# State steps of an SSD group: results of odd steps in other banks, and the growth product in a place of its own

**Profiler page.** One profiled execution on the slowest core, in us unless ns is written; L12 is line 12 of the kernel. 1 busy time (PEld: TensorE's weight loads), 2 busy tenths in 40 slices (PEclk: granted clock), 3 DMA queues, 4 the chain that ended last, 5 costly groups with the idle time before them and its releaser, 6 DMA issues.

```text
span 2833.4 us, 39304 instructions
## 1 busy us (share of the span) xinstructions
PE 2713.7 (96%) x16595; PEld 2125.1 (75%) x16595; DVE 922.8 (33%) x1751; ACT 406.7 (14%) x806; POOL 314.8 (11%) x200
## 2 busy tenths in 40 slices
PE   8999999999999999999999989999999999999998
PEld 5666565689999999999998865656555665655687
DVE  3444353547776444544430021111110111100312
ACT  2212120212222000000011110000000000000412
POOL 0000000245556000200010000000000000000000
PEclk9999999999999999999999989999999999999999
DMA  5644354333443333333345339999999999999631
GB/s 150 197 140 130 115 147 126 93 97 97 127 127 92 117 119 119 119 119 119 116 129 219 106 154 390 432 430 427 429 430 425 432 426 425 425 421 428 235 119 45
DMA packets 228076, 637.17 MB, mean 225 GB/s; under 512 B 10316, under 2 KB 199268, under 8 KB 208164
## 3 DMA queue, kind: packets, MB, share of 16 engines
q1 hardware_dynamic: 213840, 605.18, 56.0%
q0 software_dynamic: 10864, 27.57, 3.2%
q10 hardware_dynamic: 3274, 3.01, 0.3%
HBM read 616.18 MB, written 30.04 MB: 228 GB/s over the span
## 4 chain that ended last, share of the span: by engine, by line
PE 85%; DMA 10%; DVE 3%; issue 1%; ACT 1%; DVEq 0%; SPq 0%; POOL 0%; ACTq 0%; POOLq 0%
PE bank L1663 31%; PE bank L1565 14%; PE bank L1834 13%; DMA arena<-in_w_exp_up_dram 10%; PE bank L1798 6%; PE bank L1761 6%; PE bank L1911 6%; PE bank L1853 4%; PE bank L1628 0%; DVE arena L1153 0%; DVE arena L1370 0%; PE bank L1517 0%; PE bank L1716 0%; PE bank L1715 0%; DMA arena<-expert_rows 0%
## 5 line engine op out<-in xcount | busy, mean ns | idle before, releaser
L1663 PEld LDWEIGHTS bank<-arena 128*128 128x128 f32 x5376 | 877.3, 190 | 11.7 <-issue 7.2
L1663 PE MATMUL bank<-arena 128*128 128x192 f32 x5376 | 879.9, 327 | 5.9 <-issue 5.3
L1834 PE MATMUL bank<-arena 128*64 128x256 f32 x4096 | 469.0, 390 | 53.7 <-DMA arena<-in_w_exp_up_dram 33.7
L1834 PEld LDWEIGHTS bank<-arena 128*64 128x64 f32 x4096 | 304.9, 141 | 218.7 <-DMA arena<-in_w_exp_up_dram 40.5
L1565 PE MATMUL bank<-arena 128*128 128x384 f32 x1248 | 407.4, 489 | 0.0
L1565 PEld LDWEIGHTS bank<-arena 128*128 128x128 f32 x1248 | 237.5, 191 | 168.0 <-issue 6.0
L1853 PE MATMUL bank<-arena 128*64 128x512 f32 x1024 | 226.8, 595 | 11.6 <-DVE arena L1411 11.6
L630 POOL TENSOR_TENSOR arena<-arena 128x1024 f32<-128x1024 f32 x72 | 192.1, 2669 | 155.1 <-DMA arena<-in_w_in_dram 141.2
L1798 PEld LDWEIGHTS bank<-arena 128*128 128x128 f32 x1536 | 177.6, 194 | 22.6 <-issue 22.6
L1798 PE MATMUL bank<-arena 128*128 128x128 f32 x1536 | 184.7, 279 | 4.6 <-DVEq L1388 4.6
L1405 DVE TENSOR_TENSOR arena<-arena,bank 128x256 f32<-128x256 f32 x32 | 13.5, 421 | 524.0 <-PE bank L1834 524.0
(11 more groups left out here) (342 smaller groups left out, 1668.4 us busy)
## 6 DMA issues: line engine op xcount, KB each, us to landing
arena<-in_w_exp_up_dram SPq DMA_DIRECT2D x32, 4096.0 KB, 19.6
arena<-in_w_exp_down_dram SPq DMA_DIRECT2D x32, 4096.0 KB, 18.8
arena<-in_w_in_dram SPq DMA_DIRECT2D x48, 2048.0 KB, 8.3
arena<-in_w_exp_gate_dram SPq DMA_DIRECT2D x16, 4096.0 KB, 27.6
arena<-in_w_exp_gate_dram SPq DMA_DIRECT2D x32, 2048.0 KB, 24.1
arena<-in_w_out_m_dram SPq DMA_DIRECT2D x8, 2048.0 KB, 8.3
arena<-in_w_out_r_dram SPq DMA_DIRECT2D x8, 2048.0 KB, 8.6
arena<-in_w_o_dram SPq DMA_DIRECT2D x8, 2048.0 KB, 9.2
```

Source lines behind the costliest of these rows:

```text
L1663: last = mm(bank, stationary[:, k, :], moving[:, k, :], start=(k == 0), stop=(k == HK - 1))
L1834: last = mm(banks[2 * x + i][h * SLOTS:(h + 1) * SLOTS, 0:FF // 2], xe[:, k, x * SLOTS:(x + 1) * SLOTS], wk[:, h * (FF // 2):(h + 1) * (FF ...
```

**Old kernel.**

| | before |
|---|---|
| time, median of 3 | 2830.19 us (2829.67 to 2833.12) |
| profiled execution: time, span | 2834.89 us, 2833.4 us |
| TensorE matmul busy | 2713.7 us (96%) |
| vector engine busy | 922.8 us (33%) |
| ScalarE, GpSimd busy | 406.7 us (14%), 314.8 us (11%) |
| mean granted TensorE clock | 0.986 of full speed |
| stretch 400 to 422 us (steps of group 2): TensorE, vector engine busy, clock | 20.32 us, 15.84 us, 0.99 |
| stretch 532 to 561 us (steps of group 3): TensorE, vector engine busy, clock | 25.50 us, 20.73 us, 0.82 |
| chain that ended last, 1st group's steps and on | projections from 158.39, 289.95 and 421.94 us; next stage from 560.40 us, then a pause of 5.30 us at 571.00 us |

**Task.**

```python
cb = jnp.einsum('bclgn,bcsgn->bclsg', cc, bc)
y_diag = jnp.einsum('bclsg,bclsgh,bcsghp->bclghp', cb, decay_in, xdt)
chunk_states = jnp.einsum('bcsgn,bcsgh,bcsghp->bcghpn', bc, decay_out, xdt)
def step(h, inp):
    dec, st = inp
    return dec[..., None, None] * h + st, h
...
y_off = jnp.einsum('bclgn,bcghpn,bclgh->bclghp', cc, h_prev, jnp.exp(a_cum))
y = (y_diag + y_off)
...
y_ssm = y_ssm + lp['d_skip'].astype(f32)[:, None] * xs.astype(f32)
y_ssm = _rms_norm(y_ssm.reshape(b, L, SSM_INNER) * jax.nn.silu(z.astype(f32)), lp['g_ssm'])
```

**Modification.** The carried product and the product within chunks of steps 1 and 3 go to banks 0 and 1 (the projections' banks), those of steps 0 and 2 stay in banks 4 and 5. The product of growth and carried results goes to the convolution's buffer `acc[0]` and no longer over the growth, so that the decays are read from the growth itself. TensorE's waits change with the banks: a step's products wait for the reading of the step before the last, and the next group's projections wait for the reading of step 3. The load of the next group's decays and growth waits for the last state update too.

```diff
-SSD_LINKS, LRU_LINKS = 50, 23
+SSD_LINKS, LRU_LINKS = 42, 23
...
-        dec = rh.take(NSEQ)
...
+        def carry_bank(j):
+
+            return 4 if j % 2 == 0 else 0
+
...
                 sp.wait_ge(y_mm, 4 * g + 1)
+                sp.wait_ge(hn_done, 4 * g + 1)
                 sp.dma_start(decay, acum_d[ds(g * HPG, HPG), :].partition_broadcast(128)).then_inc(cum_loaded, 16)
...
                     yt, gr = ytmp[j % 2], growth[:, j, :]
                     dve.wait_ge(y_mm, 4 * g + j + 2)
-                    link(V.tensor_copy(dec, gr[:, SEQ + SLEN - 1:T:SLEN]))
-                    link(TT(gr[:, 128:T], gr[:, 128:T], banks[4][:, 128:T], ALU.mult))
-                    op = STT(yt, xsT[:, j, :], dskip[:, ds(4 * g + j, 1)], banks[5][:, 0:T], ALU.mult, ALU.add)
+                    carried = acc[0][:, 128:T]
+                    TT(carried, gr[:, 128:T], banks[carry_bank(j)][:, 128:T], ALU.mult)
+                    op = STT(yt, xsT[:, j, :], dskip[:, ds(4 * g + j, 1)], banks[carry_bank(j) + 1][:, 0:T], ALU.mult, ALU.add)
                     op.then_inc(y_free, 1)
                     dve.wait_ge(y_free, 4 * g + j + 2)
-                    link(TT(yt[:, 128:T], yt[:, 128:T], gr[:, 128:T], ALU.add))
+                    link(TT(yt[:, 128:T], yt[:, 128:T], carried, ALU.add))
                     TT(yt, yt, Y[:, 4 * g + j, :], ALU.mult).then_inc(y_done, 1)
 
                     hb = h0[j]
                     dve.wait_ge(st_mm, 4 * g + j + 1)
-                    link(TT(hb, hb, spread(dec, NST), ALU.mult))
+                    link(TT(hb, hb, spread(gr[:, SEQ + SLEN - 1:T:SLEN], NST), ALU.mult))
...
                     for c in range(2):
                         pe.wait_ge(proj_free, 10 * g + m + c + 1)
+                        if m == 0 and not isinstance(g, int):
+                            pe.wait_ge(y_free, g * 4 + 1)
...
                 def within_chunks(j):
-                    pe.wait_ge(y_free, 4 * g + j + 1)
+                    if j:
+                        pe.wait_ge(y_free, 4 * g + j)
+                    if j == 1:
+                        pe.wait_ge(proj_free, 10 * g + 12)
                     for t in range(NT):
                         for h in range(2):
-                            mm(banks[5][h * 64:h * 64 + 64, t * 128:(t + 1) * 128],
+                            mm(banks[carry_bank(j) + 1][h * 64:h * 64 + 64, t * 128:(t + 1) * 128],
...
-                    mm(banks[4][:, 128:256], hT0[:, j * 128:(j + 1) * 128], CT[:, 128:256], start=True, stop=True)
+                    mm(banks[carry_bank(j)][:, 128:256], hT0[:, j * 128:(j + 1) * 128], CT[:, 128:256], start=True, stop=True)
...
-                        last = mm(banks[4][:, s], h0T[:, b, :], CT[:, s], start=True, stop=True)
+                        last = mm(banks[carry_bank(j)][:, s], h0T[:, b, :], CT[:, s], start=True, stop=True)
...
                 elif bank_of[v, n] < 2:
                     pe.wait_ge(proj_free, 42)
+                    pe.wait_ge(y_free, KC + 1)
```

**Estimate beforehand.** TensorE, 96% busy, was taken to bound the kernel, with gains only where it idles or slows around the state steps. Boundaries 2.7 us plus last group 2.0 us gave 4.7 us less: 2825.4 us, range 2820.5 to 2829.2.

**Outcome.** Run time stayed within half a per cent, down by 0.16%.

The kernel took 2828.11 us (median of 20 runs, 2824.14 to 2831.79) against 2831.95 us before (20 runs, 2829.5 to 2837.18): a ratio of 0.9984, 95% interval 0.9977 to 0.9990, so 4.5 us less by the ratio (3.84 us by the medians), with 2.8 to 6.5 us in the interval.

The account below looks back on a forecast made before the run.

Parts of the forecast that it names:

- the three boundaries: From each group's state steps to the next group's projections: 0.8 to 1.1 us less each, 2.7 us in all.
- the last group: In the last group, step 1's multiplication comes near 548.4 and the stores of states follow it: 2.0 us gained.
- The copy of the decays: In each state step on the vector engine: removing the copy with its gap saves 0.20 us.
- a wait between two neighbours: Behind the growth product on the vector engine: removing the chain wait, with independent neighbours overlapping, saves 0.24 us a step.
- a step of group 2: In group 2, paced by the vector engine: the step's period falls by 0.44 us, from 5.61 to 5.17 us.
- TensorE's own work in a step: In each state step: about 5.0 us, still below the vector engine's predicted period of 5.17 us.
- The second pair of banks: Only keeps TensorE out of the way; projections waiting for step 3's reading give back 0.3 to 0.4 us per boundary.
- step 0 gains nothing: In the last group, step 0's all-SBUF addition still stands behind GpSimd, so no time is won there.
- a stretch of lower clock more or less at a boundary: At a boundary, one dip of TensorE's clock fewer or more moves the total gain by 1 to 2 us.
- The way to slower that I named: Waiting ahead of projections idles TensorE, keeping its clock at half level into each group: 2837 us; slower given 0.04.

**Why the prediction was right in its direction and its size, and where a step missed.**

I forecast 4.8 us less than the 2830.19 us known then, most likely within 0.2%. Measured were 3.84 us less by the medians of 20 runs each (2831.95 to 2828.11 us), a ratio of 0.9984 with the interval 0.9977 to 0.9990, and 4.68 us less in the two traces between the first state step and the end of the last stores of states. Of these, 3.34 us are the three boundaries (from a group's first state step to the next group's first projection), 0.62 us the projections behind them and 0.69 us the last group. That the sum meets the forecast of 4.7 us is in part luck: the boundaries gave more than I gave them, the projections gave something I hadn't counted, and the two made up for 1.3 us missing in the last group.

**The main cause: a shorter queue on the vector engine.** It set the pace of the state steps. The copy of the decays went (0.20 us) and so did a wait between two neighbours that no longer depend on each other (0.23 us), and a step of group 2 went from 5.61 to 5.17 us, as forecast. The two shares are read from the timeline; no run took out one without the other. With this part alone, and banks 4 and 5 for every step as before, the kernel took 2823.48 us against 2832.29 beside it (ratio 0.9959, 0.9943 to 0.9975), so this part alone brings the gain. The three boundaries took 53.58 us with it, 57.98 before. TensorE's own work in a step, which I put at about 5.0 us, measured 4.90 us in a group where nothing held it up.

**The second pair of banks gains nothing and costs a little.** The full change puts the results of steps 1 and 3 into the projections' banks. I said that this only keeps TensorE out of the way, and took 0.3 to 0.4 us off at each boundary, since the next group's projections must wait until step 3 is read. It was 0.35 on the mean (0.23, 0.42 and 0.41): the three boundaries took 54.64 us with the full change and 53.58 us without the banks. With the banks alone the kernel took 2836.55 us, a ratio of 1.0017 (1.0005 to 1.0029). With the pairs exchanged, so that step 3 uses banks 4 and 5, the boundaries were at 53.60 us again; the whole time, 2826.45 against 2827.67 us for the full change beside it (11 runs each, intervals that overlap), doesn't resolve so small a difference.

**The three boundaries together:** forecast 2.7 us, measured 57.98 - 54.64 = 3.34 us. The rest beyond the forecast is mostly the second, from 19.95 to 18.38 us, where TensorE was at the lower clock already in the trace of the kernel before (a pair of products of 1.13 us took 1.79).

**The last group: the step that missed.** I forecast that the stores of states follow step 1's multiplication and that the next stage comes 2.0 us earlier. The multiplication did come 2.7 us earlier, counted from step 0's products (12.56 us behind them, where it had been 15.26), but the stretch, up to the end of the stores, shrank by 0.69 us only (39.33 to 38.64). What failed is the step from the multiplication to the stores: the store of step 1's states came 2.71 us earlier, that of step 2's only 0.37 us. I had said that step 0 gains nothing, as its addition stands behind GpSimd, and it gained little (its state multiplication came 0.5 us earlier). I had not carried that on to TensorE, which needs step 0's states, stood idle 2.35 us and then ran at 1.2 GHz for about 13 us, until its products for step 2 were 2.05 us late and the store of step 2's states became what was waited for. With GpSimd's first sum for the next stage cut short in the full change, the idle time was 0.44 us, the clock stayed at full level over the first three steps, and the stretch took 33.77 us in place of 38.64. GpSimd's shorter queue doesn't explain it, as GpSimd stood idle 2.96 to 4.16 us ahead of each of the first three stores in the full change. The same cut in the kernel before brought 39.33 to 38.37 us only, as there the copy made TensorE idle (2.05 us). The Trainium skill says in "SBUF — State Buffer", section "🔬 SBUF: two separate sides", that a vector operation with two inputs in SBUF and a GpSimd operation that reads SBUF lock each other out for a whole instruction. This trace agrees: in step 0 an addition and the gating multiplication, both with two inputs in SBUF, took 2.01 and 2.46 us in place of 0.42 and 0.56 beside GpSimd operations, and the two operations that read a bank took their usual 0.42 and 0.61 us.

**The clock.** I allowed 1 to 2 us either way for a stretch of lower clock more or less at a boundary. A block of projections behind a boundary took 82.8 us or 83.7 to 84.5 us. It was long in two of three groups in each of two traces of the kernel before (one of them with the short sum), in one of three in each of three traces with the full change's banks, and in all three with the banks alone. It was never long in the six with the vector engine's part alone or with the pairs exchanged. This goes roughly with TensorE's idle time in the state steps and ahead of the projections, 1.6 to 2.4 us with the banks alone, 1.3 us in the long cases before and 0.25 us at most in those six; but two boundaries with 0.8 us were followed by full clock and three of six with some 0.65 us or less were not. So the wait for step 3's reading isn't the only cause, as the kernel before doesn't have it, and its share isn't shown. In the last group the evidence is more direct. The way to slower that I named, low clock behind each boundary, is what the banks alone did: 253.01 us for the three blocks against 250.80 before, and 2836.55 us where I had said 2837.

**What to carry to other kernels.**

Ask which engine's queue is never empty before giving another one more room: here an operation and one self-made wait less on the vector engine paid, and a second pair of banks did not, since the engine that it freed was not the one that was late. Where buffers are taken from the next phase, let the last step use those that the next phase does not need; two pairs in the wrong order cost 0.35 us at each boundary. Where an expected gain hangs on one engine in a chain, follow it to the next wait of every other engine: here an idle stretch of 2.35 us on TensorE was followed by some 13 us at half clock, and a gain of 2.71 us at one store had shrunk to 0.37 us at the next.

**What the runs showed of the hardware.**

- A wait of the vector engine on its own last operation showed as 0.15 us between two operations, where independent ones overlapped by 0.08: 0.23 us for this link.
- TensorE's granted clock fell to 0.50, the 1.2 GHz level, in or behind idle stretches of 2.03 us (before), 2.35 us (after) and 2.05 us (before, with the short sum), in a phase of small products. Behind one of 0.44 us the same products ran at full clock (1.13 us). The low clock lasted some 10 to 13 us and made a pair of such products take 2.08. The Trainium skill describes in "TensorE: Matmul & The Clock Gate", section "HAM oscillation — how this bites in real kernels", how a kernel that waits between bursts falls back to the low clock and starts the next burst cold. These rows agree in kind; the waits in that page's kernel are longer than the idle stretches here.
- With the short sum in the full change, the next stage's first 64 products took 12.87 us, where they took 10.64 us in the plain full change. A wait of 2.04 us stood ahead of them, but the clock had begun to fall before it, behind a wait of 1.12 us (0.77 from 550.0 to 550.6 us, 0.50 from there on).
